# A pair-tiled encoder kernel: joins, final norm, DRAM weight layout and unit making rearranged, and the output projection's products alternated between bank sets

### What is the reference?

```python
def rmsnorm(x, g):
    x32 = x.astype(jnp.float32)
    y = x32 * lax.rsqrt(jnp.mean(x32 * x32, axis=-1, keepdims=True) + EPS)
    return (y * g.astype(jnp.float32)).astype(x.dtype)
...
def even_layer(x, g, w_in, conv_w, pool_w, pool_scale, w_out):
    h = rmsnorm(x, g)
    p = jnp.einsum('bsd,de->bse', h, w_in)
    a_h, a_b, a_c, a_z, b_v, b_z = jnp.split(p, EVEN_SPLITS, axis=-1)
    y_a = short_conv_mixer(a_h, a_b, a_c, conv_w) * jax.nn.silu(a_z)
    y_b = multiscale_pool_mixer(b_v, pool_w, pool_scale) * jax.nn.silu(b_z)
    y = jnp.concatenate([y_a, y_b], axis=-1)
    return x + jnp.einsum('bse,ed->bsd', y, w_out)


def odd_layer(x, g, w_in, sgu_norm_g, sgu_ws, sgu_bs, fnet_w, w_out):
    h = rmsnorm(x, g)
    p = jnp.einsum('bsd,de->bse', h, w_in)
    c_u, c_v, c_z, d_f, d_z = jnp.split(p, ODD_SPLITS, axis=-1)
    y_c = chunked_sgu(c_u, c_v, sgu_norm_g, sgu_ws, sgu_bs) * jax.nn.silu(c_z)
    y_d = fourier_mixer(d_f, fnet_w) * jax.nn.silu(d_z)
    y = jnp.concatenate([y_c, y_d], axis=-1)
    return x + jnp.einsum('bse,ed->bsd', y, w_out)
```

### Which lines change?

- `o` runs its products in the order P2, P1, P5, P6, P3, P7, P4 instead of P2, P1, P6, P7, P5, P4, P3; the sums, the last additions and the squares of the norm change their order to fit.
- In `cu` VectorE joins C12 ahead of the four multiplies of P4 instead of behind them.
- The final norm's rows of block 0 are all scaled behind the mixes of `cz`; two of them used to be scaled ahead of the C11 join. Their stores move to fit.
- The cast weights lie in DRAM as they lie in the slots, one contiguous run of 8 KB per partition instead of rows of 1 KB (`wb_in0`, `wb_df`) or 2 KB (`wb_out0`).
- The 24 units are made two to a block over 12 blocks, instead of three to a block over 8.

```diff
@@ -54,7 +54,8 @@
 STORED = ("P1", "P2", "P6", "P5", "P7", "P4", "P3")
 ORDER_X = ("P1", "P2", "P6", "P7", "P5", "P4", "P3")
 ORDER_Y = ("P2", "P1", "P6", "P7", "P5", "P4", "P3")
-PRODS = {"cv": ORDER_X, "dz": ORDER_X, "cz": ORDER_Y, "cu": ORDER_Y, "o": ORDER_Y}
+ORDER_A = ("P2", "P1", "P5", "P6", "P3", "P7", "P4")
+PRODS = {"cv": ORDER_X, "dz": ORDER_X, "cz": ORDER_Y, "cu": ORDER_Y, "o": ORDER_A}
 
 
 def build(NB):
@@ -102,9 +103,9 @@
     idx_d = din("idx", [128, NTILE], I32)
     y_d = nc.dram_tensor("y", [NT, D], F32, kind="ExternalOutput").ap()
 
-    wb_in0 = dscr("wb_in0", [D, 6144], BF16)
-    wb_out0 = dscr("wb_out0", [2048, D], BF16)
-    wb_df = dscr("wb_df", [D, D], BF16)
+    wb_in0 = dscr("wb_in0", [12, 128, 4096], BF16)
+    wb_out0 = dscr("wb_out0", [4, 128, 4096], BF16)
+    wb_df = dscr("wb_df", [2, 128, 4096], BF16)
     WU = dscr("WU", [NUNIT, 128, 2048], BF16)
     X1 = dscr("X1", [NT, D], F32)
     HT = dscr("HT", [NU, 128, 4096], BF16)
@@ -356,22 +357,20 @@
...
                             e.wait_ge(*slot_in(kind, i, c))
-                            e.dma_start(out=wb_out0[c * 512:(c + 1) * 512, :].rearrange("(k p) d -> p k d", p=128),
-                                        in_=ring[b][:].rearrange("p (k d) -> p k d", k=4)).then_inc(ring_saved[b], 16)
+                            e.dma_start(out=wb_out0[c], in_=ring[b][:]).then_inc(ring_saved[b], 16)
                             return
...
-                            dst = wb_in0[:, c * 512:(c + 1) * 512]
-                        e.dma_start(out=dst.rearrange("(k p) e -> p k e", p=128),
-                                    in_=ring[b][:].rearrange("p (k e) -> p k e", k=8)).then_inc(ring_saved[b], 16)
+                            dst = wb_in0[c]
+                        e.dma_start(out=dst, in_=ring[b][:]).then_inc(ring_saved[b], 16)
 
                     def load_w(w):
                         kind, i, c, last = loads[w]
@@ -380,19 +379,16 @@
...
-                            o = ring[b][:].rearrange("p (k e) -> p k e", k=8)
-                            s = wb_in0[:, c * 512:(c + 1) * 512].rearrange("(k p) e -> p k e", p=128)
+                            s = wb_in0[c]
                         elif kind == "df":
...
-                            o = ring[b][:].rearrange("p (k d) -> p k d", k=4)
-                            s = wb_out0[c * 512:(c + 1) * 512, :].rearrange("(k p) d -> p k d", p=128)
-                        e.dma_start(out=o, in_=s).then_inc(ring_loaded[b], 16)
+                            s = wb_out0[c]
+                        e.dma_start(out=ring[b][:], in_=s).then_inc(ring_loaded[b], 16)
 
                     load_x(2)
                     for w in range(8):
@@ -1008,12 +1004,12 @@
                     store_x1(0)
                     for i in range(2, NU + 2):
                         j = i - 2
-                        casting = 3 <= i < 11
+                        casting = 3 <= i < 15
                         for r in range(4):
                             e.wait_ge(*evd("t1", j, r))
                         e.dma_start(out=HT[j], in_=HF[:, 0:4096]).then_inc(ht_out, 16)
                         if casting:
-                            unit_load((i - 3) * 3)
+                            unit_load((i - 3) * 2)
                         if 11 <= i < 15:
                             cast_mc((i - 11) * 2)
                             ncast += 1
@@ -1021,10 +1017,10 @@
                             store_x1(i - 1)
                         store_f(j)
                         if casting:
-                            for n in range(3):
+                            for n in range(2):
                                 if n:
-                                    unit_load((i - 3) * 3 + n)
-                                unit_make((i - 3) * 3 + n)
+                                    unit_load((i - 3) * 2 + n)
+                                unit_make((i - 3) * 2 + n)
                         if 11 <= i < 15:
                             cast_mc((i - 11) * 2 + 1)
                             ncast += 1
@@ -1345,7 +1341,7 @@
                             elif P == "P4":
                                 e.wait_ge(*evd("zd", p, 1, 7))
                             elif P in SUMS:
-                                e.wait_ge(sy_done, 4 * p + SUMS[P])
+                                e.wait_ge(sy_done, 4 * p + {"P5": 1, "P6": 2, "P3": 3, "P7": 4}[P])
                             for q in range(4):
                                 reuse(e, "o", p, P, q)
                             for half in range(2):
@@ -1524,7 +1520,7 @@
                     for p in range(NP):
                         keep("cv", p, "P1", SA)
                         if p:
-                            y_squares(p - 1, 0)
+                            y_squares(p - 1, 1)
                         keep("cv", p, "P6", SB)
                         keep("cv", p, "P7", SA)
                         squares(p, 0)
@@ -1548,8 +1544,8 @@
                         keep("o", p, "P1", SA)
                         keep("o", p, "P6", SB)
                         keep("o", p, "P7", SA)
-                        y_squares(p, 1)
-                    y_squares(NP - 1, 0)
+                        y_squares(p, 0)
+                    y_squares(NP - 1, 1)
 
                 def rotate(e, g, bk):
                     for q in range(2):
@@ -1721,12 +1717,10 @@
                         mix(p, 0, range(4))
                         gate(p, 1)
                         spread(p, 1)
-                        if p:
-                            normal(0, (0, 1))
                         join("cz", p, "C11")
                         mix(p, 0, range(4, 8))
                         if p:
-                            normal(0, (2, 3))
+                            normal(0, range(4))
                         join("cz", p, "C22")
                         join("cz", p, "C12")
                         mix(p, 1, range(4))
@@ -1736,12 +1730,12 @@
                         times_cu(p, "C11")
                         join("cu", p, "C22")
                         times_cu(p, "C22")
+                        join("cu", p, "C12")
                         for q in range(4):
                             e.wait_ge(gc_done, 16 * p + PIECE["P4"] + q + 1)
                             e.wait_ge(*full("cu", p, "P4", q))
                             e.tensor_tensor(out=GC[:, 1, q, :], in0=bank("cu", p, "P4", q)[:], in1=GC[:, 1, q, :], op=ALU.mult
                                             ).then_inc(*drained("cu", p, "P4", q))
-                        join("cu", p, "C12")
                         times_cu(p, "C12")
                         e.wait_ge(vn_done, 8 * (p + 1))
                         e.wait_ge(*evd("zd", p, 1, 7))
@@ -1751,14 +1745,14 @@
                         e.wait_ge(*cu_of(p, "C12", 3))
                         e.wait_ge(sy_done, 4 * p + 1)
                         e.tensor_tensor(out=SY2, in0=SY1, in1=GC[:, 0], op=ALU.subtract).then_inc(sy_done, 1)
-                        e.tensor_tensor(out=GC[:, 1], in0=GC[:, 0], in1=GC[:, 1], op=ALU.subtract).then_inc(sy_done, 1)
                         e.wait_ge(sy_done, 4 * p + 2)
                         e.wait_ge(*evd("zd", p, 0, 7))
                         e.tensor_tensor(out=SY4, in0=GZ[:, 0], in1=SY2, op=ALU.subtract).then_inc(sy_done, 1)
+                        e.tensor_tensor(out=GC[:, 1], in0=GC[:, 0], in1=GC[:, 1], op=ALU.subtract).then_inc(sy_done, 1)
                         residual(p, 0, 0, "P2")
                         residual(p, 1, 1, "P5")
+                        residual(p, 0, 1, "P3")
                         residual(p, 1, 0, "P4")
-                        residual(p, 0, 1, "P3")
                     variance(NP - 1)
                     normal(1, range(4))
                     normal(0, range(4))
@@ -1837,13 +1831,12 @@
                         if p:
                             store_y(p - 1, 1, range(4))
                         if p:
-                            store_y(p - 1, 0, (0, 1))
                             for r in range(2, 4):
                                 e.wait_ge(y_out[4 + r], 16 * p)
                         scale(p, 1)
                         gates(p, 0, range(4))
                         if p:
-                            store_y(p - 1, 0, (2, 3))
+                            store_y(p - 1, 0, range(4))
                         gates(p, 0, range(4, 8))
                         gates(p, 1, range(4))
                         gates(p, 1, range(4, 8))
```

More of the change, by code:

```diff
@@ L364, in save_w @@
                                 e.wait_ge(*evd("fd", c, k))
-                            dst = wb_df[:, (c - 6) * 512:(c - 5) * 512]
+                            dst = wb_df[c - 6]
                         elif c in (8, 9):
@@ L387, in load_w @@
                                 e.wait_ge(*slot_saved(WLOAD[("fd", 0, c)]))
-                            o = ring[b][:].rearrange("p (k e) -> p k e", k=8)
```

(2 more changed lines are left out.)

### What does the profiler show before the change?

One profiled execution on the slowest core, in us unless ns is written; L12 is line 12 of the kernel. 1 busy time (PEld: TensorE's weight loads), 2 busy tenths in 40 slices (PEclk: granted clock), 3 DMA queues, 4 the chain that ended last, 5 costly groups with the idle time before them and its releaser, 6 DMA issues. The chain is left out here.

```text
span 3715.0 us, 59522 instructions; the slowest of 8 cores (3679.0 to 3715.0 us)
## 1 busy us (share of the span) xinstructions
PE 3489.6 (94%) x18184; PEld 1690.6 (46%) x18184; DVE 2211.6 (60%) x4104; ACT 1410.9 (38%) x2458; POOL 988.8 (27%) x996
## 2 busy tenths in 40 slices
PE   6999999889999999999999859899999999999996
PEld 2444444444444444444444448444444444444442
DVE  2456555645655755564555737657585857667584
ACT  3233333323333333343333136526253443526251
POOL 1000244433212211000000020262443335262442
PEclk9999999999999999999999979999999999999998
DMA  9896676799877988677666568565666556565653
GB/s 207 160 249 211 214 224 212 227 256 268 247 250 243 251 253 245 211 220 244 207 214 198 204 187 281 195 206 187 221 204 224 208 199 226 184 221 187 221 202 133
DMA packets 447362, 807.90 MB, mean 217 GB/s; under 512 B 19536, under 2 KB 308944, under 8 KB 440144
## 3 DMA queue, kind: packets, MB, share of 16 engines
q1 hardware_dynamic: 386016, 625.98, 53.2%
q0 software_dynamic: 61040, 178.12, 16.9%
HBM read 680.12 MB, written 162.53 MB: 227 GB/s over the span
## 5 line engine op out<-in xcount | busy, mean ns | idle before, releaser
L456 PE MATMUL bk<-s_hT,s_ring 128*128 128x512 bf16 x5760 | 1262.4, 381 | 24.4 <-DMA s_ring<-wb_in 18.3
L456 PEld LDWEIGHTS bk<-s_hT,s_ring 128*128 128x128 bf16 x5760 | 564.0, 98 | 710.1 <-issue 43.8
L484 PE MATMUL bk<-s_ring,s_YG 128*128 128x512 bf16 x1792 | 391.4, 380 | 8.4 <-DMA s_ring<-wb_out 8.4
L1481 ACT ACTIVATE s_SA<-bk 128x512 f32<-128x512 f32 x320 | 188.2, 598 | 482.9 <-PE bk L1359 230.5
L1335 PE MATMUL bk<-s_hA,s_ringb 128*128 128x512 bf16 x1536 | 345.7, 381 | 5.4 <-DMA s_ringb<-WU 5.4
L849 DVE TENSOR_TENSOR s_xr<-bk,s_xr 128x512 f32<-128x512 f32 x128 | 86.9, 690 | 358.6 <-PE bk L484 292.3
L484 PEld LDWEIGHTS bk<-s_ring,s_YG 128*128 128x128 bf16 x1792 | 175.2, 98 | 218.7 <-issue 12.0
L588 ACT ACTIVATE s_YG<-bk 128x512 bf16<-128x512 f32 x256 | 153.2, 598 | 295.2 <-PE bk L456 295.2
L1335 PE MATMUL bk<-s_S,s_ringb 128*128 128x512 bf16 x1152 | 260.4, 379 | 0.9 <-DVE s_SA L1596 0.9
L1335 PEld LDWEIGHTS bk<-s_hA,s_ringb 128*128 128x128 bf16 x1536 | 149.0, 98 | 185.1 <-issue 12.9
L468 PE MATMUL bk<-s_ring,s_HF 128*128 128x512 bf16 x1024 | 225.3, 381 | 3.1 <-ACT s_HF L582 3.1
(11 more groups left out here) (187 smaller groups left out, 5162.9 us busy)
## 6 DMA issues: line engine op xcount, KB each, us to landing
s_ring<-wb_in SPq DMA_DIRECT2D x168, 1024.0 KB, 8.4
s_ringb<-WU SPq DMA_DIRECT2D x336, 512.0 KB, 4.4
s_ring<-wb_out SPq DMA_DIRECT2D x60, 1024.0 KB, 6.6
s_xr<-x SPq DMA_DIRECT2D x68, 512.0 KB, 10.0
s_ring<-wb_df SPq DMA_DIRECT2D x32, 1024.0 KB, 15.9
X<-s_xr POOLq DMA_DIRECT2D x64, 512.0 KB, 6.9
s_xn<-x SPq DMA_DIRECT2D x14, 2048.0 KB, 18.2
WU<-s_wp POOLq DMA_DIRECT2D x24, 896.0 KB, 7.8
```

The lines of the kernel that those rows point to most:

```text
L456: ins = e.matmul(out=bank(*key)[:], lhsT=sv[:, k, ec * 128:(ec + 1) * 128], rhs=h[:, k, :], start=(k == 0), stop=(k == 7))
L484: ins = e.matmul(out=bank("out", j, m)[:], lhsT=Y[:, ek, r * 128:(r + 1) * 128], rhs=sv[:, ek % 4, hf * 512:(hf + 1) * 512], start=(ek == ...
L1481: e.activation(out=dst[:, q, :], in_=bank(kind, p, P, q)[:], func=AF.Copy).then_inc(*drained(kind, p, P, q))
```

### How fast was the old version?

| | |
|---|---|
| Time, median of 3 | 3715.84 us |
| Profiled execution: time, span of the slowest core (core 3) | 3716.71 us, 3715.0 us |
| Spans of the 8 cores | 3679.0 to 3715.0 us |
| Mean granted TensorE clock of the cores | 0.977 to 0.981 |
| Busy: PE, DVE, ACT, POOL | 3489.6 us (94%), 2211.6 (60%), 1410.9 (38%), 988.8 (27%) |
| 500 to 1000 us: PE busy, matmuls, clock | 473.83 us, x2323, 0.97 |
| 1000 to 1500 us: PE busy, matmuls, clock | 499.94 us, x2507, 1.00 |
| DMA queue of the weight slots: median us from issue to landing | 8.4 (`wb_in`), 6.6 (`wb_out`), 15.9 (`wb_df`) |
| Packets under 2 KB, of all packets | 308944 of 447362 |

### What did the forecast say?

TensorE, busy 94% of the span, bounds the kernel, so only its waits and the low clock behind them can be won. 25 + 10 + 11 = 46 us, shaded to 43, gives 3673 us (3645 to 3702).

### Faster or slower?

The edit saved 1.5% of the run time.

The changed kernel takes 3657.5 to 3659.7 us where the kernel before takes 3715.3 to 3715.8: a ratio of 0.9846, 95% interval 0.9818 to 0.9875, or 57 us less. (Both kernels also have executions in which the cores of one die run at a lower clock; all times and ratios here leave those out, so a run's time is that of its undisturbed executions.)

A forecast was written before the change was run, and what follows sets the result against it.

The forecast's parts named there:

- layer 0's pace: Layer 0: contiguous slots and spread units win 20 of 27 us of weight-slot waits, and 5 us of low clock.
- The join of C12: Start of `o` in layer 1: P2's wait falls from 2.97 to about 1.1 us, low clock goes; 3.6 us a pair.
- The new order of `o`: Layer 1's `o`: P5 waits about 2 us for P2's banks; two 1.0 us waits move, to P4 and next cv P1.
- The net for join and order together: Layer 1's `o`: 1.6 us won a pair, 13 us in all, or almost nothing if the clock falls after P5's wait.
- The final norm: Layer 1's `cz`: moving two rows behind the mixes frees the spatial products' banks 2.5 us earlier; 11.4 us of waits go.
- The way to the other side: `o` and layer 0: P5 waits 5 us a pair, 1.7 us low clock behind; DRAM waits stay; about 3740 us.

### Why was the prediction right?

It forecast 3673 us (3645 to 3702), 43 us less than before. Measured were 3657.5 to 3659.7, 57 us less, inside the range and the right way. That TensorE's waits were where time could be won held. Not all its steps did.

**The main cause: layer 0's pace.** Some 29 of the 54 us of the mean span were won in layer 0. Its main cause is that only two units, not three, stand ahead of the X1 stores in GpSimd's queue. Making two a block in the kernel before, and nothing else, took 27.5 us from layer 0 and gave a ratio of 0.9937. The step forecast 25 us there, 20 of waits and 5 of low clock; the waits for slots fell from a mean of 22.9 to 3.5 us, and the low clock and what else goes with it, not split, gave the other 10. The size was nearly right, the reason was not spelt out: the prediction gave the contiguous layout and the spreading together, without the way in which either would act.

Spreading alone does not speed a load (9.1 us from issue to landing of a `wb_in` slot in that kernel, 8.4 before) and still removes the waits. It works through order. The rows of x go into the buffers that X1 is stored from, so SyncE's queue can't load them before GpSimd has issued those stores. With three units a block that queue stood 7.7 to 30.6 us by core for the stores of X1, and slot loads that did not need them stood behind it; with two it never stood for them. Moving just those stores ahead of the third unit, at the same traffic, took the slot waits to a mean of 6.6 us. It won only 10.7 us of layer 0, since other stores of GpSimd's queue came late instead. The traces also show where it matters. The prediction had all units made between 500 and 1000 us; on core 3 eleven of the 24 were stored from 1015 to 1420 us, three to a block too, and TensorE waited for no slot there (on the other cores 2.4 us at most). In those blocks GpSimd was early: it stood idle for 12.5 to 13.9 us until the rows of X1 were ready. At 622.18, 746.44 and 836.26 us it issued the four stores of X1 with no wait, being late.

The Trainium skill, page "DMA: Bandwidth & Descriptors", section "Anatomy of one DMA — SWDGE (gpsimd) path", says that a semaphore wait happens on the issuing sequencer before dispatch. Its section is on GpSimd's DMAs; the trace shows the same for SyncE's, whose queue is idle from 615.1 to 629.69 us, with the slot loads that did not need the stores behind it.

The queue is not the whole of the waits, though. The layout cuts the landing of a `wb_in` slot from 8.4 to 7.3 us. With it, but three units a block, SyncE's queue stood as long as before (23.3 us in the mean, before 21.5), and yet the waits for slots fell from 22.9 to 9.1 us and layer 0 took 14 us less. With two units a block the layout moved nothing: taken away again it left the start of the Fourier transform where it was (2164.5 against 2163.9 us). So TensorE waits where late issues meet slow loads, and either change takes away most of the wait; the parts don't add up.

**The join of C12, forecast 3.6 us a pair: right.** P2's wait went from 2.97 to 1.05 us and, where the clock had fallen, P2 itself from 8.75 to 7.07 us; in the mean that is 3.4 us a pair. With the old order and the early join all 56 pairs seen took 50.66 to 50.83 us in `o`, the full clock throughout.

**The new order of `o`, forecast to give back 2 us a pair: right, and worth stating as a loss.** P5 waits 2.48 us for banks that VectorE empties behind four sums of 2.28 us each. The prediction also had the next pair's first product wait 1.0 us behind P4. It does not wait: the products of `cv` ask for their banks one at a time and those of `o` for all four at once, so only P4 after P7 pays (1.03 us). Behind the early join `o` takes 52.43 us in the mean of 56 pairs with the new order and 50.67 with the old, so the order gave back 1.8 us. The net for join and order together was forecast at 1.6 us a pair and is 1.6: 1.9 at P2's start, less 0.3 from there to the next pair (52.43 against 52.09 us in the mean). Eight pairs make 13 us, as the prediction said; its sum then used 10 without a reason, and 3 of the missing 14 us lie there. What the prediction did not draw from its own terms is that the order is a loss: with the old order put back the kernel takes 3645.7 to 3647.2 us, 11 to 12 us less than the change as made, and 162.0 us a pair instead of 163.78. Join and order also don't add up: with the late join put back under the new order the kernel takes 3660.4 us, hardly more, since P5's wait (19.9 us in eight pairs) then vanishes as P2's returns.

**The final norm, forecast 11 us: right for its waits.** The wait for the C11 join did go, 11.4 to 0.2 us. A new one of 5.4 us for GpSimd's scaling, which the prediction had not seen, came. Of the 3.1 us that a pair won, 1.5 are outside of `o` and P2's wait, and there the norm is what changed; with it split again that stretch is 1.45 us longer. Yet with the norm split again the kernel was 20 us slower, not 10: beside those waits, the clock fell behind P5's wait in 34 of 56 pairs instead of 10. The way to the other side that the prediction feared, low clock behind P5's wait, was thus real, and came out rare with the rest of the change in place. That was luck: the prediction gave no reason for it, and none is shown.

**The clock.** The granted clock rose from 0.977 to 0.981 by core to 0.983 to 0.987. In the kernel before `o` took over 51.9 us in 49 of 56 pairs and 50.7 in the other seven: P2 behind a wait of 2.97 us mostly ran at 1.2 GHz for a stretch (on core 0 the granted clock is 0.61 and 0.54 from 2953 to 2955 and to 2957 us, and 1.00 behind it) that cost 1.7 us. The Trainium skill, page "TensorE: Matmul & The Clock Gate", section "A second HAM failure mode: psum-queue depth-cycling", tells of a kernel that cycles through PSUM banks and whose short idles between groups make the clock swing; the traces agree only in part, as three waits of about 1.0 us in each `o` brought no fall in 56 pairs, and one of 2.48 us brought one in 10.

### What carries over to other kernels?

When an engine waits for a DMA, look first at when its queue issued the load and what that queue stood for. An in-order queue passes the lateness of another engine's store on to every load behind it. Here either an earlier issue or a faster layout took away most of the wait, so try each alone before you credit both. And when you move one store in a queue, look at what stands behind it: here four other stores went out 5 us later and cost much of what was won.

Before products are reordered so that bank sets alternate, find what empties the banks: if that engine has a block of sums queued ahead (here four of 2.28 us), the earlier reuse meets the wait that the alternation was to avoid. Test each part of a bundle by itself: here one part cost 11 us inside a change that won 57.

### What was not expected of the hardware?

The same wait of 2.5 us in the same place drew a fall of TensorE's clock in 10 of 56 pairs in one kernel (11 and 10 in two others with the same layer 1) and in 34 of 56 in another whose pairs were 1.45 us longer in waits. A wait's length alone did not say what it cost. What set it was not tried.
